# Moving the pooled rows' neighbour sums, means and split into the folded stage

**Profiler page.** The page is one execution under the profiler, slowest core; times in us unless marked ns, Lnnn a source line. Parts: engine busy times, 40 slices in busy tenths (PEclk is TensorE's granted clock), DMA queues, the critical chain, the costliest instruction groups (busy, mean ns, idle before and its releaser), DMA issues.

```text
span 327.5 us, 4089 instructions; the slowest of 8 cores (321.1 to 327.5 us)
## 1 busy us (share of the span) xinstructions
PE 304.6 (93%) x1609; PEld 253.5 (77%) x1609; DVE 204.1 (62%) x250; ACT 169.1 (52%) x257; POOL 14.6 (4%) x33
## 2 busy tenths in 40 slices
PE   7599989799996989899999999999999999999990
PEld 4497656666996877898888888888888888888880
DVE  0857344869488887567776666666666666666335
ACT  3766253576864743476554555555555555542322
POOL 1122111110000000000000000000000000000001
PEclk9979999799997999999999999999999999999997
DMA  6999899988003990615665444545444544520003
GB/s 171 278 307 298 267 331 324 343 239 309 20 0 103 351 350 32 252 69 192 238 254 195 180 177 180 191 184 186 176 190 179 190 187 190 193 66 0 0 2 128
DMA packets 15061, 61.58 MB, mean 188 GB/s; under 512 B 2193, under 2 KB 2577, under 8 KB 12226
## 3 DMA queue, kind: packets, MB, share of 16 engines
q1 hardware_dynamic: 15042, 61.32, 54.6%
HBM read 60.27 MB, written 1.05 MB: 187 GB/s over the span
## 4 chain that ended last, share of the span: by engine, by line
PE 73%; DVE 10%; DMA 8%; ACT 5%; issue 2%; SPq 1%; POOL 1%; DVEq 0%; ACTq 0%
PE ps L985 23%; PE ps L987 12%; PE ps L250 10%; PE ps L251 10%; PE ps L252 10%; DMA w_raw<-in_wz 6%; PE ps L931 4%; PE ps L965 2%; DMA x_ext<-in_x_ext 2%; DVE wo_lo L246 2%; ACT wo_hi L469 1%; DVE w_lo L246 1%; PE ps L973 1%; ACT junk L437 1%; ACT mean L483 1%
## 5 line engine op out<-in xcount | busy, mean ns | idle before, releaser
L246 DVE TENSOR_TENSOR w_lo<-w_raw,w_hi 128x1024 fp32r<-128x1024 f32 (+1 forms) x56 | 92.0, 1643 | 50.3 <-ACT w_hi L539 29.8
L985 PE MATMUL ps<-xf,w_hi 128*128 128x512 f32 x320 | 113.8, 398 | 0.0
L987 PE MATMUL ps<-xf,w_lo 128*128 128x256 f32 x320 | 89.8, 281 | 0.0
L985 PEld LDWEIGHTS ps<-xf,w_hi 128*128 128x128 f32 x320 | 60.1, 188 | 14.7
L987 PEld LDWEIGHTS ps<-xf,w_lo 128*128 128x128 f32 x320 | 60.4, 189 | 0.8
L531 ACT ACTIVATE w_hi<-w_raw 128x2048 fp32r<-128x2048 f32 x22 | 41.9, 1903 | 1.7 <-DMA w_raw<-in_w 1.7
L622 ACT ACTIVATE g<-ps 128x256 f32<-128x256 f32 x44 | 16.3, 375 | 49.9 <-PE ps L987 48.4
L250 PE MATMUL ps<-xT_hi,w_hi 128*128 128x290 f32 (+2 forms) x96 | 32.3, 336 | 5.8 <-DVE w_lo L246 3.7
L251 PE MATMUL ps<-w_lo,h_hi 128*128 128x512 f32 x88 | 34.5, 392 | 0.0
L250 PE MATMUL ps<-w_hi,h_hi 128*128 128x512 f32 x88 | 34.5, 392 | 0.0
L252 PE MATMUL ps<-w_hi,h_lo 128*128 128x512 f32 x88 | 34.2, 389 | 0.0
(11 more groups left out here) (122 smaller groups left out, 384.6 us busy)
## 6 DMA issues: line engine op xcount, KB each, us to landing
w_raw<-in_w SPq DMA_DIRECT2D x22, 1024.0 KB, 5.7
w_raw<-in_w SPq DMA_DIRECT2D x22, 512.0 KB, 3.3
xfold<-in_x_fold SPq DMA_DIRECT2D x8, 1024.0 KB, 15.1
w_raw<-in_wz SPq DMA_DIRECT2D x12, 512.0 KB, 12.5
wo_raw<-in_wo SPq DMA_DIRECT2D x8, 512.0 KB, 14.8
x_ext<-in_x_ext SPq DMA_DIRECT2D x2, 512.0 KB, 5.6
wfour_raw<-in_wfour SPq DMA_DIRECT2D x2, 512.0 KB, 13.3
xm<-in_x_own SPq DMA_DIRECT2D x1, 1024.0 KB, 9.0
```

What stands on the lines that cost most here:

```text
L246: return nc.vector.tensor_tensor(out, whole, hi.bitcast(F32), ALU.subtract)
L985: nc.tensor.matmul(out.rearrange("p n q t -> p (n q t)"), hi[:, k, :], xf[:, k, :, :, :].rearrange("p n q t -> p (n q t)"), start=(k == 0) ...
L987: ins = nc.tensor.matmul(out[:, :, 0, :], lo[:, k, :], xf[:, k, :, 0, :], start=False, stop=(k == KT - 1))
```

**Timings so far.**

| what | us |
|---|---|
| time, median of 3 runs (lowest, highest) | 327.86 (326.96, 328.26) |
| the profiled execution: its own time | 329.26 |
| its span on the slowest core, core 7 | 327.5 |
| spans of the eight cores | 321.1 to 327.5 |
| TensorE busy, of the span | 304.6 |
| VectorE busy | 204.1 |
| ScalarE busy | 169.1 |

**Task.**

```python
xn = rmsnorm(x, g_mix[l])
z = xn @ w_in[l]
b_gate, c_gate, h = z[..., 0:c0], z[..., c0:2 * c0], z[..., 2 * c0:3 * c0]
u_f = z[..., 3 * c0:3 * c0 + FOURIER_DIM]
u_p = z[..., 3 * c0 + FOURIER_DIM:]
y_a = short_gated_conv(b_gate, c_gate, h, w_conv[l])
y_b = fourier_mix(u_f, w_fourier[l])       # fft2 over positions and head columns
y_c = multiscale_pool(u_p, w_pool[l], pool_scale[l])
x = x + jnp.concatenate([y_a, y_b, y_c], axis=-1) @ w_out[l]
x = x + swiglu(rmsnorm(x, g_ffn[l]), w1[l], w3[l], w2[l])
return rmsnorm(x, g_final)

def multiscale_pool(u, w_p, scale):        # 4 groups of 96 columns, windows 2, 4, 8, 16
    ...
    for g, w in enumerate(POOL_WINDOWS):
        ...                                # lo, hi = t -+ w // 2, clipped; cnt = hi - lo
        mean = (cs[:, hi, g] - cs[:, lo, g]) / cnt
        outs.append(mean - uf[:, :, g])
    pooled = jnp.stack(outs, axis=2).astype(u.dtype)
    y = jnp.einsum("bsgd,gde->bsge", pooled, w_p).reshape(b, s, POOL_DIM)
    return y * scale
```

**Change tried.** The sums, means, edges and difference of the pooled rows are issued within the steps of the folded stage, in two parts, and so are the splits of the pooled rows and of the pooling weights. `win_a` and `win_b` move to memory in the third slot of the folded operands and behind it, `pr` and its high part to the space of the `ys` tiles. Loads of the output weights are issued later than before; the means and the splits leave the stretch behind the folded rows. The first of the pooled results is copied once all three are done.

```diff
@@ -167,12 +167,12 @@
         (AT_EXT, AT_EXT + 4 * K, AT_EXT + 8 * K, AT_EO + 16 * K, AT_EO + 20 * K, AT_EO + 24 * K, AT_EO + 28 * K, AT_TRIG))]
     wo_raw, wo_lo = zip(*[in_place(f"wo{n}", at, [P, D]) for n, at in enumerate(
         (AT_END, AT_END + 4 * K, AT_END + 8 * K, AT_END + 12 * K, AT_EO - 8 * K, AT_EO - 4 * K, AT_RAW, AT_RAW + 4 * K))])
-    win_a, win_b = place(nc, AT_FOLD, ("win_a", [P, CT, EXT]), ("win_b", [P, CT, EXT]))
+    win_a, win_b = place(nc, AT_EO + 24 * K, ("win_a", [P, CT, EXT]), ("win_b", [P, CT, EXT]))
     (xm,) = place(nc, AT_FOLD, ("xm", [P, 2, D]))
     at_hi, at_lo = place(nc, AT_EO, *pair("at", [P, KT, 2, P]))
     (ab_sb,) = place(nc, 48 * K, ("ab_sb", [P, 2, D]))
-    pr, pr_lo = in_place("pr", 48 * K, [P, CT, OWN])
-    (pr_hi,) = place(nc, 51 * K, ("pr_hi", [P, CT, OWN], F32R))
+    pr, pr_lo = in_place("pr", AT_YS + 13 * K, [P, CT, OWN])
+    (pr_hi,) = place(nc, AT_YS + 5 * K, ("pr_hi", [P, CT, OWN], F32R))
     fa, fb = place(nc, AT_XT, ("fa", [P, FC, 2, P]), ("fb", [P, FC, 2, P]))
     ab, ab_lo = in_place("ab", AT_XT + 4 * K, [P, FC, 2, OWN])
     (ab_hi,) = place(nc, AT_XT + 8 * K, ("ab_hi", [P, FC, 2, OWN], F32R))
@@ -347,23 +347,24 @@
         sp.dma_start(wp_raw[:, :, :], t["wp"].rearrange("p (k c) -> p k c", c=P)).then_inc(wp_ld, 16)
         w_load(6)
         fold_load(6)
-        wo_load(0)
-        wo_load(1)
         w_load(7)
         fold_load(7)
+        wo_load(0)
+        w_load(8)
+        wo_load(1)
         wo_load(2)
+        w_load(9)
         wo_load(3)
-        w_load(8)
+        w_load(10)
+        sp.dma_start(tab[:, :, :, :], t["turn"].to_broadcast([P, 4, 2, P])).then_inc(tab_ld, 16)
         wo_load(4)
         wo_load(5)
-        w_load(9)
-        w_load(10)
-        sp.dma_start(tab[:, :, :, :], t["turn"].to_broadcast([P, 4, 2, P])).then_inc(tab_ld, 16)
-        wo_load(6)
-        wo_load(7)
         w_load(11)
         sp.wait_ge(pr_done, 1)
         sp.dma_start(g_ffn[:, :], t["g_ffn"].to_broadcast([P, D])).then_inc(gffn_ld, 16)
+        wo_load(6)
+        wo_load(7)
+        sp.wait_ge(fsum, 14)
         sp.dma_start(xm[:, :, :], t["x_own"].rearrange("(n p) d -> p n d", p=P)).then_inc(xm_ld, 16)
         sp.wait_ge(z_mm, NZ)
         w13_load(0)
@@ -472,13 +473,14 @@
             act.wait_ge(wp_ld, 16)
             nc.scalar.activation(wp_hi[:, :, :], wp_raw[:, :, :], ACT.Copy).then_inc(wph, 1)
 
-        def pool_means():
-
-            act.wait_ge(conv_ld, 64)
+        def pool_means(part):
+
+            if part == 0:
+                act.wait_ge(conv_ld, 64)
             c = slice(HALO, EXT - HALO)
-            for q, p0, p1, w, n in ((0, 0, 96, win_a, 1), (0, 96, P, win_b, 2), (1, 0, 64, win_b, 2),
-                                    (1, 64, P, win_a, 3), (2, 0, 32, win_a, 3), (2, 32, 64, win_b, 4),
-                                    (2, 64, P, win_b, 4)):
+            tiles = ((0, 0, 96, win_a, 1), (0, 96, P, win_b, 2), (1, 0, 64, win_b, 2), (1, 64, P, win_a, 3),
+                     (2, 0, 32, win_a, 3), (2, 32, 64, win_b, 4), (2, 64, P, win_b, 4))
+            for q, p0, p1, w, n in (tiles[0:3], tiles[3:7])[part]:
                 act.wait_ge(sums, n)
                 ins = nc.scalar.activation(mean[p0:p1, q, :], w[p0:p1, q, c], ACT.Copy, scale=inv_w[p0:p1, q:q + 1])
                 ins.then_inc(means, 1)
@@ -577,9 +579,15 @@
                 z_out(i + 1)
             if i + 2 < NF:
                 fold_square(i + 2)
-            if i in (5, 6):
-                wf_split(i - 5)
-        wp_split()
+            if i in (3, 4):
+                pool_means(i - 3)
+            elif i == 5:
+                wp_split()
+                wf_split(0)
+            elif i == 6:
+                act.wait_ge(pr_done, 1)
+                nc.scalar.activation(pr_hi[:, :, :], pr[:, :, :], ACT.Copy).then_inc(prh, 1)
+                wf_split(1)
         w_split(10)
         for side in range(2):
             act.wait_ge(dft_mm, NF)
@@ -592,15 +600,12 @@
             wo_split(i)
         for side in range(2):
             at_split(side)
-        pool_means()
         z_out(10)
-        act.wait_ge(pr_done, 1)
-        nc.scalar.activation(pr_hi[:, :, :], pr[:, :, :], ACT.Copy).then_inc(prh, 1)
         conv_hi(2)
         for i in range(CT, KT):
             wo_split(i)
         for o in range(CT):
-            act.wait_ge(p_mm, max(2, o + 1))
+            act.wait_ge(p_mm, CT)
             nc.scalar.activation(ys_hi[:, 5 + o, :], yp_ps(o), ACT.Copy, scale=pscale[:, o:o + 1]).then_inc(ysp_h, 1)
         act.wait_ge(ab_done, 2)
         nc.scalar.activation(ab_hi[:, :, :, :], ab[:, :, :, :], ACT.Copy).then_inc(abh, 1)
@@ -682,7 +687,7 @@
             dve.wait_ge(wph, 1)
             split_lo(wp_lo[:, :, :], wp_raw[:, :, :], wp_hi[:, :, :]).then_inc(wpl, 1)
 
-        def pool_sums():
+        def pool_sums(part):
 
             def double(n, dst, src, tiles, by, margin):
                 lo, hi = margin, EXT - margin
@@ -690,12 +695,15 @@
                 nc.vector.tensor_tensor(dst[:, tiles, lo:hi], src[:, tiles, lo - by:hi - by], src[:, tiles, lo + by:hi + by],
                                         ALU.add).then_inc(sums, 1)
 
-            dve.wait_ge(z_act, CT)
-            dve.wait_ge(fsum, 14)
-            nc.vector.tensor_tensor(win_a[:, :, 1:EXT], pu[:, :, 0:EXT - 1], pu[:, :, 1:EXT], ALU.add).then_inc(sums, 1)
-            double(1, win_b, win_a, slice(0, 3), 1, 2)
-            double(2, win_a, win_b, slice(1, 3), 2, 4)
-            double(3, win_b, win_a, slice(2, 3), 4, 8)
+            if part == 0:
+                dve.wait_ge(z_act, CT)
+                nc.vector.tensor_tensor(win_a[:, :, 1:EXT], pu[:, :, 0:EXT - 1], pu[:, :, 1:EXT], ALU.add).then_inc(sums, 1)
+                double(1, win_b, win_a, slice(0, 3), 1, 2)
+            else:
+                dve.wait_ge(means, 1)
+                double(2, win_a, win_b, slice(1, 3), 2, 4)
+                dve.wait_ge(means, 3)
+                double(3, win_b, win_a, slice(2, 3), 4, 8)
 
         def pool_rest():
 
@@ -705,7 +713,6 @@
                 ins = nc.vector.tensor_tensor(mean[:, :, c], mean[:, :, c], edge[:, n, :, :], ALU.mult)
             ins.then_inc(edges, 1)
             dve.wait_ge(edges, 1)
-            dve.wait_ge(ab_tr, 2)
             for o0, e0, n in PIECES:
                 ins = nc.vector.tensor_tensor(pr[:, :, o0:o0 + n], mean[:, :, e0 - HALO:e0 - HALO + n], pu[:, :, e0:e0 + n],
                                               ALU.subtract)
@@ -823,25 +830,30 @@
             if Z[i][0] == BZ:
                 conv_lo(Z[i][1])
             z_out(i + 1)
-            if i == 4:
-                for c in range(FC):
-                    wf_gain(c)
-            elif i in (6, 7):
-                wf_split(i - 6)
+            if i == 2:
+                pool_sums(0)
+            elif i == 3:
+                wf_gain(0)
+            elif i == 4:
+                pool_sums(1)
+                wf_gain(1)
+            elif i == 5:
+                pool_rest()
+            elif i == 6:
+                wp_split()
+                wf_split(0)
+            elif i == 7:
+                dve.wait_ge(prh, 1)
+                split_lo(pr_lo[:, :, :], pr[:, :, :], pr_hi[:, :, :]).then_inc(prl, 1)
+                wf_split(1)
         w_split(10)
-        wp_split()
         conv_lo(1)
         w_split(11)
+        for n in range(CT):
+            wo_split(n)
         for side in range(2):
             at_split(side)
-        pool_sums()
-        wo_split(0)
         z_out(10)
-        pool_rest()
-        wo_split(1)
-        dve.wait_ge(prh, 1)
-        split_lo(pr_lo[:, :, :], pr[:, :, :], pr_hi[:, :, :]).then_inc(prl, 1)
-        wo_split(2)
         z_out(11)
         conv_lo(2)
         turn_back()
```

**Forecast.** TensorE was taken as the limit once the pooled rows, which VectorE and ScalarE delayed, were ready. Gains 2.7 + 1.5 + 0.9 = 5.1 us, less 0.3 allowed, from 327.86 us: 323.0 us predicted, between 320.8 and 325.8.

**Outcome.** The edit saved 1.5% of the run time.

The kernel after the change takes 323.79 us in the median of five runs (322.07 to 339.83), the kernel before 328.26 us (326.96 to 344.10); the ratio is 0.9851 with a 95% interval of 0.9824 to 0.9878. The medians differ by 4.5 us; the forecast time lay 4.9 us under the 327.86 us of before, and its terms make 5.1 - 0.3 = 4.8 us. The time is inside the forecast's range of 320.8 to 325.8 us. The gain of 1.5% is clear of noise but small: against a bar of 2%, both the forecast and the result would count as the same. The spans of the cores fell from 321.1 to 327.5 us to 317.3 to 321.8 us in the profiled executions.

What follows compares the result with a forecast made beforehand.

Steps and rivals of the forecast that it cites:

- TensorE's wait of 2.67 us for the low part of the pooled rows: After TensorE's last Fourier product: idle 2.67 us, to go once the pool chain moves into the folded stage.
- 1.5 us of slow clock: At the 21 pooled products behind the idle stretch: 4.06 us would become 2.5, saving 1.5 us.
- the wait of 0.9 us for the output weights' low part: Before the pooled output blocks: with VectorE relieved, output-weight splits are ready in time, so 0.9 us goes.
- the folded stage would cost 0.3 us: Folded stage: means precede the sixth table's scaling, some 3 us later and just in time; 0.3 us allowed.
- The free 2.3 us in the window of 66 to 75 us: ScalarE in the folded stage: read as having 6.72 us of work in 9 while TensorE is busy throughout.
- the new order of the loads counts nothing: Seventh and eighth projection weights could land earlier, but TensorE is not waiting for them there; gain counted as nothing.

**Why the prediction was right in its main term and where it missed.**

The main cause of the gain is that the pooled rows are ready before TensorE asks for them. With the pool chain moved and the loads left as they were, the stretch from the Fourier product to the feed-forward stage took 33.4 us, as against 38.9 us before, and the mean span of cores with an unreduced clock was 319.2 us, as against 324.2; with the loads alone moved they were 39.1 and 323.2 us. The chain was moved as a whole, so what each of its pieces gives is not shown.

- **That TensorE's wait of 2.67 us for the low part of the pooled rows would go, and 1.5 us of slow clock with it**, held. Between the slowest cores of the two traces, from the start of the Fourier product to the start of the pooled one took 8.57 us before and 5.74 us after, 2.8 less; the 21 pooled products took 4.06 and 2.49 us, 1.6 less. The clock is in the granted clock of the windows: 0.72 in 100 to 105 us before, 1.00 after. The Trainium skill, in "TensorE: Matmul & The Clock Gate", section "What's actually happening", puts it that "the default state is throttled, and activity releases the throttle"; the trace agrees, in that the slow products were those behind an idle stretch.
- **That the wait of 0.9 us for the output weights' low part would go**, held: from the small Fourier product behind the convolution's output blocks to the feed-forward stage it took 17.97 us before and 16.91 after, 1.1 less. Together the stretch gave 5.4 us on the slowest cores, and 5.1 us in the mean of all eight, where 5.1 were forecast.
- **That the folded stage would cost 0.3 us, as ScalarE's means came about 3 us later and just in time for the sixth table**, was too low. The delay was sized well, 2.2 us for the second part of the means and 0.2 to 0.5 us for the sums, but the room for it was read on one core. In the kernel before, ScalarE began the sixth table 3.5 us ahead of TensorE's use of it on core 7, the core that was read, but 1.0 to 1.1 us ahead on three others. After the change TensorE waited 0.4 to 1.1 us for this table on five of eight cores, and 0.2 and 1.3 us for the fifth, which has the first part of the means ahead of it, on two. With the pool chain moved and the loads as before it waited 0.3 to 2.4 us for the sixth on all eight. The eight transform steps then took 50.4 us in the mean against 49.3, and with the new loads 48.6 against 47.3: about 1.1 to 1.3 us for the means, though part of the second difference is one weight that came late. Putting the means behind those tables took the waits away and brought one of 0.5 to 1.35 us at the seventh. The free 2.3 us in the window of 66 to 75 us said nothing of this: even after the change ScalarE was idle for 1.6 to 3.0 us between the fifth and the sixth table, but waiting for loads, with the means and the table queued behind them.
- **That the new order of the loads counts nothing, because TensorE was not waiting for the weights**, failed. It was read from 66 us on, on core 7. That core stood for weights before: TensorE waited 2.11 us for the seventh at 60.1 us, in a transform step that took 11.5 us where 7.5 us is the least, and four other cores stood for weights at 71 to 74 us (0.3 to 0.6 us each). With the loads alone moved, the transform steps took 47.3 us on every core, against 47.3 to 53.7 us (mean 49.3). That is 2.0 us, of which some 0.4 us is the fifth weight, issued before any load that was moved and late on two cores of that one execution. What is left more than paid for the means.
- **What the prediction did not see is a new wait ahead of the Fourier product**, 0.3 to 2.3 us on six cores, which makes the stretch from the last transform step to that product 1.2 us longer in the mean. TensorE now begins its last transform step at about 74 us on most cores, but the twelfth projection weight is taken up at 80 to 84 us, hardly sooner than before, and three splits of output weights now stand on VectorE between it and the turned rows. Those three splits make 0.8 to 0.9 us of the wait: with the turned rows split first, the one core that tells had no wait, where 0.9 us were to be expected, and where only the loads had been moved a weight as late gave 1.35 us of wait instead of 2.31. Holding 2.5 MB of later loads back did not bring the weight sooner: on one core it took 7.4 us with nothing issued behind it. The Trainium skill, in "DMA: Bandwidth & Descriptors", section "Queues, rings and completion order", says that each DMA engine consumes the descriptors of a ring in their order; this agrees with a weight that can be late with nothing behind it. What makes it late is open.

So 323.0 us were forecast and 323.8 us came, with a gain of 4.5 us in the medians. It came close partly by luck: of the terms that it missed or set too low, the 2.0 us of the loads (0.4 of them chance) stand against some 1.2 us lost at the tables and 1.2 us at the late weight. The two parts of the change do not quite add up either: alone they shorten the mean span by 5.0 and 1.0 us, together by 5.1, though a difference of 0.9 us is within what executions of one kernel differ by.

**What to carry to other kernels.**

Work that decides when the bottleneck engine resumes is worth moving into an earlier stage, and the gain is the idle stretch plus the slow clock behind it; both are read from the timeline rows at the wait. Cost the place that it moves to by the order of work there and not by a window's share of free time: the room is the time between the helper engine's service and TensorE's use of it, on every core (here 1.0 to 3.9 us for one table), and idle time ahead of a late load is no room for work queued behind that load. Read a table of waits whole, too: its largest row, left aside, was worth 3.7 us on the slowest core. When an early stage is shortened, look at once at the last load that it needs, on all cores, since the next limit may stand there and the slowest core need not be the one to show it.

**What the runs showed of the hardware beyond that.**

The same idle time did not always cost clock. After the change, core 0 and core 2 both stood for 2.31 us ahead of the Fourier product. Windows behind that wait, first core 0, then core 2 (length; busy time of TensorE, its weight loads, VectorE, ScalarE and GpSimd; granted clock, DMA share, GB/s):

```profile
92.00:93.00 1.00, 1.00 (x10) 1.00 (x10) 0.52 (x1) 0.42 (x1) 0.00 (x0) 1.00 0.89 254
93.00:96.00 3.00, 3.00 (x17) 3.00 (x16) 1.50 (x5) 1.86 (x3) 0.00 (x0) 0.50 0.56 238
```

```profile
91.00:94.00 3.00, 2.91 (x24) 2.94 (x25) 1.90 (x6) 0.93 (x3) 0.00 (x0) 1.00 0.85 328
```

Core 0 fell to 0.50, the lower of the two levels (1.2 GHz), 1.4 us after it had resumed work, while core 2 stayed at 1.00 (2.4 GHz). Its Fourier product took 98.92 - 91.62 = 7.3 us, core 2's 96.91 - 91.09 = 5.8 us. So a wait of this length costs 0 or 1.5 us of clock besides itself, and one core's trace doesn't tell which of the two another run will have.
